# Routing of the grouped experts reordered: tokens stationary in the router product, first group gathered and split by pairs, gate steps later

## The reference, cut to the part around the change

Two layers, each a mixer followed by a mixture of 16 experts in 4 groups of 4. A token goes to one group and, there, to two experts.

## Time and profile before

| | |
|---|---|
| median time, three runs | 1169.8 us |
| the profiled execution, its time / its span | 1168.96 us / 1167.0 us |
| TensorE (PE) busy | 1098.2 us, 94% |
| VectorE (DVE) busy | 923.3 us, 79% |
| ScalarE (ACT) busy | 695.5 us, 60% |
| share of the chain that ended last: PE, DVE, issue, ACT | 74%, 10%, 8%, 5% |

### The profile page before, as it was taken

One profiled execution on the slowest core, in us unless ns is written; L12 is line 12 of the kernel. 1 busy time (PEld: TensorE's weight loads), 2 busy tenths in 40 slices (PEclk: granted clock), 3 DMA queues, 4 the chain that ended last, 5 costly groups with the idle time before them and its releaser, 6 DMA issues.

```text
span 1167.0 us, 14878 instructions
## 1 busy us (share of the span) xinstructions
PE 1098.2 (94%) x5578; PEld 918.8 (79%) x5578; DVE 923.3 (79%) x843; ACT 695.5 (60%) x611; POOL 260.9 (22%) x144
## 2 busy tenths in 40 slices
PE   2799999899999999999989989999999999999997
PEld 2797885686887887878878887988778778788786
DVE  6788575567989889899856587586788998998988
ACT  2644455444876777667645453444467776777665
POOL 0875344210003003030003277441000020300300
PEclk9999999999999999999999999999999999999999
DMA  9857888571998989889845656655459888898881
GB/s 384 358 221 302 310 324 312 190 288 64 369 329 321 367 315 337 323 322 373 301 165 211 259 236 256 251 218 226 178 197 388 301 328 337 322 365 313 334 337 55
DMA packets 46840, 332.22 MB, mean 285 GB/s; under 512 B 5185, under 2 KB 5441, under 8 KB 7105
## 3 DMA queue, kind: packets, MB, share of 16 engines
q1 hardware_dynamic: 46784, 331.48, 74.3%
HBM read 330.41 MB, written 1.05 MB: 284 GB/s over the span
## 4 chain that ended last, share of the span: by engine, by line
PE 74%; DVE 10%; issue 8%; ACT 5%; DMA 1%; POOL 1%; DVEq 0%; SPq 0%; ACTq 0%; POOLq 0%
PE ps L595 22%; PE ps L396 20%; PE ps L617 11%; PE ps L418 10%; DVE w_low L283 3%; PE ps L525 3%; ACT w_high L277 3%; DMA ring<-stream_dram 1%; PE ps L604 1%; PE ps L491 1%; PE ps L729 1%; DVE ada_acc L1111 1%; POOL ada_acc L1026 1%; DVE area L1111 1%; DVE scratch L1445 1%
## 5 line engine op out<-in xcount | busy, mean ns | idle before, releaser
L283 DVE TENSOR_TENSOR w_low<-ring,w_high 128x2048 fp32r<-128x2048 f32 x262 | 621.9, 2389 | 122.0 <-ACT w_high L277 119.9
L277 ACT CAST w_high<-ring 128x2048 fp32r<-128x2048 f32 x262 | 499.4, 1913 | 208.9 <-PE ps L595 66.1
L1026 POOL TENSOR_TENSOR ada_acc<-ada_acc,ring 128x1024 f32<-128x1024 f32 x40 | 115.2, 2881 | 292.3 <-DVE ada_acc L1111 144.0
L595 PE MATMUL ps<-w_high,h_high 128*128 128x512 f32 x512 | 161.1, 396 | 4.0 <-DVE h_low L1423 2.4
L595 PE MATMUL ps<-w_low,h_high 128*128 128x512 f32 x512 | 158.1, 390 | 0.0
L595 PE MATMUL ps<-w_high,h_low 128*128 128x512 f32 x512 | 157.9, 390 | 0.0
L1072 POOL TENSOR_TENSOR x<-x,scratch 128x512 f32<-128x512 f32 x12 | 15.3, 1301 | 500.3 <-DVE scratch L1445 500.3
L595 PEld LDWEIGHTS ps<-w_high,h_high 128*128 128x128 f32 x512 | 93.4, 188 | 24.5 <-DVE h_low L1423 2.8
L595 PEld LDWEIGHTS ps<-w_high,h_low 128*128 128x128 f32 x512 | 96.1, 188 | 20.5
L595 PEld LDWEIGHTS ps<-w_low,h_high 128*128 128x128 f32 x512 | 96.1, 188 | 20.5
L418 PE MATMUL ps<-h_high,w_high 128*128 128x256 f32 x320 | 91.5, 286 | 3.8 <-ACT area L788 3.8
(11 more groups left out here) (200 smaller groups left out, 1551.0 us busy)
## 6 DMA issues: line engine op xcount, KB each, us to landing
ring<-stream_dram SPq DMA_DIRECT2D x310, 1024.0 KB, 6.0
rows<-gate_bias_dram SPq DMA_DIRECT2D x4, 512.0 KB, 8.6
x<-x_dram SPq DMA_DIRECT2D x1, 1024.0 KB, 7.3
out_dram<-xn SPq DMA_DIRECT2D x2, 512.0 KB, 2.7
area<-decay_dist_dram SPq DMA_DIRECT2D x1, 512.0 KB, 13.5
rows<-final_g_dram SPq DMA_DIRECT2D x1, 512.0 KB, 5.0
const<-const_dram SPq DMA_DIRECT2D x1, 384.0 KB, 12.7
area<-mix_w_dram SPq DMA_DIRECT2D x1, 256.0 KB, 4.5
```

The lines of the kernel that those rows point to most:

```text
L277: act.copy(w_high[:, m % SPLIT], ring[:, n % RING]).then_inc(high_ready, 1)
L283: dve.tensor_tensor(w_low[:, m % SPLIT], ring[:, n % RING], w_high[:, m % SPLIT].bitcast(F32), ALU.subtract).then_inc(low_ready, 1)
L595: last = pe.matmul(ps[:, 2 * (e % 2) + h, :], a[:, k, 0:P], w[:, m % SPLIT, kc, h * 512:(h + 1) * 512], start=(k == 0 and i == 0), stop=(k ...
L1026: pool.tensor_tensor(acc, acc, ring[:, ADA_OF[job, kp] % RING, 1, :], ALU.add).then_inc(ada_pool, 1)
```

```diff
+COUNT_AT = SEQ + 2 * PER_GROUP
...
-            def gather(layer, g, bank):
+            def gather(layer, g, first=False):
 
                 pe.wait_ge(sel_ready, g + (5 * layer + 1))
                 for k in range(KC):
                     for t in range(TT):
-                        last = pe.matmul(ps[:, bank if k // 4 else 0, (k % 4) * P:(k % 4 + 1) * P], xn[:, t, k * P:(k + 1) * P], sel[:, t, :],
-                                         start=(t == 0), stop=(t == 1))
-                    if k % 4 == 3:
+                        last = pe.matmul(ps[:, k, 0:P] if first else ps[:, k // 4, (k % 4) * P:(k % 4 + 1) * P],
+                                         xn[:, t, k * P:(k + 1) * P], sel[:, t, :], start=(t == 0), stop=(t == 1))
+                    if first and k % 2:
+                        last.then_inc(first_done, 1)
+                    if not first and k % 4 == 3:
...
-                    last = pe.matmul(ps[0:N_EXPERTS, 4, 0:SEQ], router_w[:, k, :], h_all[:, k, :], start=(k == 0), stop=(k == KC - 1))
+                    for t in range(TT):
+                        last = pe.matmul(ps[:, 4 + t, 0:N_EXPERTS], h_all[:, k, t * P:(t + 1) * P], router_w[:, k, :],
+                                         start=(k == 0), stop=(k == KC - 1))
                 last.then_inc(logits_done, 1)
-                keep_going(7, 1)
-                pe.wait_ge(scores_by_expert, layer + 1)
-                for t in range(TT):
-                    last = pe.transpose(ps[:, 5, (t + 1) * N_EXPERTS:(t + 2) * N_EXPERTS], scratch[0:N_EXPERTS, 0, t * P:(t + 1) * P],
-                                        ident[0:N_EXPERTS, 0:N_EXPERTS])
-                last.then_inc(scores_ready, 1)
                 keep_going(7, 5)
...
-                gather(layer, 0, 3)
+                gather(layer, 0, True)
 
                 def gates_and_count():
 
                     pe.wait_ge(route_ready, layer + 1)
                     gather_gates(layer, 0)
                     for t in range(TT):
-                        last = pe.matmul(ps[:, 6, 0:GROUPS], ones[:, :], rt[:, 1, t * GROUPS:(t + 1) * GROUPS],
+                        last = pe.matmul(ps[:, 7, COUNT_AT:COUNT_AT + GROUPS], ones[:, :], rt[:, 1, t * GROUPS:(t + 1) * GROUPS],
...
-                            if s == 0:
-                                pe.wait_ge(hg_low, g * 2 + (10 * layer + 1))
-                            if s == 2:
-                                pe.wait_ge(hg_low, g * 2 + (10 * layer + 2))
+                            if first and e == 0:
+                                pe.wait_ge(first_low, 4 * layer + j + 1)
+                            if not first and s in (0, 2):
+                                pe.wait_ge(hg_low, g * 2 + (8 * layer - 1 + s // 2))
...
-                        if s == 1 and first:
+                        if s == 2 and first:
                             gates_and_count()
...
-                act.activation(scratch[0:N_EXPERTS, 0, 0:SEQ], ps[0:N_EXPERTS, 4, 0:SEQ], ACT.Sigmoid).then_inc(scores_by_expert, 1)
+                act.activation(rt[:, 15, :].rearrange("p (t e) -> p t e", t=TT), ps[:, 4:4 + TT, 0:N_EXPERTS], ACT.Sigmoid)\
+                   .then_inc(scores_by_expert, 1)
+                split_high(act, m0 + LEAD)
+
+                for p in range(4):
+                    k, at = 2 * p, 4 * layer + p + 1
+                    act.wait_ge(first_done, at)
+                    act.activation(gathered[:, k, :], ps[:, k, 0:P], ACT.Identity,
+                                   scale=mod[:, layer, 3, k:k + 1], bias=mod[:, layer, 2, k:k + 1]).then_inc(first_act, 1)
+                    act.wait_ge(first_act, at)
+                    act.wait_ge(first_dve, at)
+                    act.copy(h_high[:, k:k + 2, 0:P], gathered[:, k:k + 2, :]).then_inc(first_high, 1)
...
+                        if s or not first:
+                            split_high(act, m0 + s + LEAD, g)
...
-                gathered_up(0)
-                gathered_high(0)
...
+            split_low(dve, M_MOE[0] + LEAD - 1)
             add_output(0, GATE_ROW[0, G1])
 
             by_place = over_f[:, 12:16]
-            link(dve.tensor_scalar(by_place, iota[:, 0:GROUPS], -1.0, float(GROUPS), ALU.mult, ALU.add))
+            link(dve.tensor_scalar(by_place, iota[:, 0:GROUPS], -1.0, float(GROUPS + 1), ALU.mult, ALU.add))
+            for e in range(PER_GROUP - 1):
+                dve.memset(rt[:, 5, :].rearrange("p (g e) -> p g e", e=PER_GROUP)[:, :, e], float(PER_GROUP - 1 - e))
...
-                b = quads(BI)
-                dve.wait_ge(scores_ready, layer + 1)
-                dve.tensor_copy(r(SC), ps[:, 5, N_EXPERTS:(TT + 1) * N_EXPERTS])
-                tt(r(BI).rearrange("p (t e) -> p t e", t=TT), ps[:, 5, N_EXPERTS:(TT + 1) * N_EXPERTS].rearrange("p (t e) -> p t e", t=TT),
+                dve.wait_ge(scores_by_expert, layer + 1)
+                tt(r(BI).rearrange("p (t e) -> p t e", t=TT), r(SC).rearrange("p (t e) -> p t e", t=TT),
                    router_b.unsqueeze(1).to_broadcast([P, TT, N_EXPERTS]), ALU.add)
 
                 pairs = r(BI).rearrange("p (a b) -> p a b", b=2)
-                higher, lower = rt[:, 2, 0:2 * TT * GROUPS], rt[:, 3, 0:2 * TT * GROUPS]
-                dve.tensor_tensor(higher, pairs[:, :, 0], pairs[:, :, 1], ALU.max)
-                tt(lower, pairs[:, :, 0], pairs[:, :, 1], ALU.min)
-                h2, l2 = (a.rearrange("p (g b) -> p g b", b=2) for a in (higher, lower))
-                dve.tensor_tensor(by_group(6), h2[:, :, 0], h2[:, :, 1], ALU.max)
-                dve.tensor_tensor(by_group(7), h2[:, :, 0], h2[:, :, 1], ALU.min)
-                tt(by_group(8), l2[:, :, 0], l2[:, :, 1], ALU.max)
-                tt(by_group(7), by_group(7), by_group(8), ALU.max)
-                tt(by_group(6), by_group(6), by_group(7), ALU.add)
+                higher, both = rt[:, 2, 0:2 * TT * GROUPS], rt[:, 3, 0:2 * TT * GROUPS]
+                dve.tensor_tensor(both, pairs[:, :, 0], pairs[:, :, 1], ALU.add)
+                tt(higher, pairs[:, :, 0], pairs[:, :, 1], ALU.max)
+                h2, b2 = (a.rearrange("p (g b) -> p g b", b=2) for a in (higher, both))
+                dve.tensor_tensor(by_group(7), b2[:, :, 0], b2[:, :, 1], ALU.max)
+                tt(by_group(6), h2[:, :, 0], h2[:, :, 1], ALU.add)
+                tt(by_group(6), by_group(6), by_group(7), ALU.max)
...
+                rank_against(1)
                 dve.wait_ge(place_done, layer + 1)
-                link(dve.scalar_tensor_tensor(by_group(12), ps[:, 5, 0:TT * GROUPS], 1.0, by_group(0), ALU.add, ALU.mult))
-                link(dve.scalar_tensor_tensor(by_group(13), by_group(12), float(P) + 0.5, by_group(12), ALU.is_lt, ALU.mult))
-                link(dve.tensor_scalar(slot_of[:, :, 0:GROUPS], by_group(13).rearrange("p (t g) -> p t g", t=TT), -1.0, None, ALU.add))
-
-            def find_ranks():
-
-                b = quads(BI)
-
-                rank = quads(10)
-                for e in range(PER_GROUP):
-                    link(dve.memset(rank[:, :, e], float(PER_GROUP - 1 - e)))
-                for d in range(1, PER_GROUP):
-                    n = PER_GROUP - d
-                    c = quads(11)[:, :, 0:n]
-                    tt(c, b[:, :, 0:n], b[:, :, d:], ALU.is_ge)
-                    tt(rank[:, :, 0:n], rank[:, :, 0:n], c, ALU.subtract)
-                    tt(rank[:, :, d:], rank[:, :, d:], c, ALU.add)
+                link(dve.scalar_tensor_tensor(slot_of[:, :, 0:GROUPS], ps[:, 5, 0:TT * GROUPS].rearrange("p (t g) -> p t g", t=TT), 1.0,
+                                              by_group(0).rearrange("p (t g) -> p t g", t=TT), ALU.add, ALU.mult))
+
+            def rank_against(d):
+
+                b, rank, n = quads(BI), quads(10), PER_GROUP - d
+                before = quads(11)[:, :, 0:n]
+                if d == 1:
+                    dve.memset(rank[:, :, PER_GROUP - 1], 0.0)
+                tt(before, b[:, :, 0:n], b[:, :, d:], ALU.is_ge)
+                tt(rank[:, :, 0:n], (quads(5) if d == 1 else rank)[:, :, 0:n], before, ALU.subtract)
+                tt(rank[:, :, d:], rank[:, :, d:], before, ALU.add)
...
-                ts(r(10), r(10), 1.5, ALU.is_lt)
-                tt(quads(10), quads(10), spread(0), ALU.mult)
-                tt(r(10), r(10), r(SC), ALU.mult)
+                place = slot_of[:, :, 0:GROUPS]
+                over = by_group(1).rearrange("p (t g) -> p t g", t=TT)
+                excess = by_group(13).rearrange("p (t g) -> p t g", t=TT)
+                link(dve.scalar_tensor_tensor(r(9), r(10), 1.5, r(SC), ALU.is_lt, ALU.mult))
+                tt(quads(10), quads(9), spread(0), ALU.mult)
...
-                split_low(dve, m0 + LEAD - 1)
+                if layer:
+                    split_low(dve, m0 + LEAD - 1)
                 find_slots(layer)
                 choose(0)
-                find_ranks()
                 dve.memset(done_mark[:, 3:4], 0.0).then_inc(banks_free, 1)
```

(61 more changed lines are left out.)

## The result

The changed kernel takes 1174.54 us (median of six, 1172.26 to 1178.48) against 1169.88 us for the kernel before in the same comparison: ratio 1.0042, interval 1.0024 to 1.0060. That is 0.42% or 4.9 us slower by the ratio (the two medians lie 4.7 us apart), where 1168.4 us was forecast. The profiled execution has a span of 1172.8 us, 5.8 us more than before, and a mean granted clock of 0.987 (0.995 before).

What follows compares the result with a forecast made beforehand. TensorE was taken to bound the experts' products, after a per-layer chain over TensorE, ScalarE and VectorE: 1169.8 - 1.45 - 1.45 + 1.55 = 1168.4 us, range 1166.3 to 1170.2.

Steps and rivals of the forecast that it cites:

- the logits still end at the pace of their inputs: Router product, layer 1: the logits' end was to stay set by their inputs, while two transposes and a copy go.
- the gather 1.1 us earlier: Routing: earlier biased add (0.6 us), shorter top-two (0.27) and fused slot step (0.4, little let through) start the gather at 844.6.
- The gain per layer: Expert steps after the gather: third weight granule starts 2.65 us earlier, of which 1.45 us stay in each layer.
- The wait of TensorE for VectorE ahead of step 2: Ahead of the third weight granule: VectorE's gate steps, pairs and low half end near 855.3, stalling TensorE 1.2 us.
- The gate products behind step 2: Gate products, 1.2 us, ran before the third weight granule and now run behind it, leaving 1.45 of 2.65 us.
- The displaced low half in layer 0: Layer 0's mixer end: low half of granule 33 ahead of the output addition makes the first scaling 1.55 us later.
- The sum: Whole kernel: 1169.8 us less 1.45 us for each layer plus 1.55 us in layer 0, giving 1168.4 us.
- The rival named: Pairs' ScalarE-VectorE exchanges: third granule gains only 1.2 us, taken back by gate products; 1.55 us lost, 1171.4 us; slower's chance 0.07.

## Why the prediction was wrong

**The main cause.** The changed kernel is 0.42% slower because the router product now moves only 16 columns over each 128 by 128 set of stationary tokens, and TensorE's clock falls from 2.4 to 1.2 GHz (granted 1.00 to 0.50) in or behind it. With nothing changed but the width of the moving operand, 128 columns for 16 (nobody reads the sums of the other 112), the changed kernel took 1.0003 of the time before (interval 0.9994 to 1.0013) instead of 1.0042 (1.0024 to 1.0060), 0.39% or 4.6 us less. In the kernel before, the narrow product alone took 1.0044 (1.0032 to 1.0056) and the wide one 1.0005 (0.9996 to 1.0015), the same 4.6 us. What the fall costs is seen directly: in layer 0 of the changed kernel the product takes 5.46 us for 3.72 and the ten filler passes behind it 3.98 us for 2.4, and TensorE reaches the slots' product after VectorE is ready for it. In layer 1 the product keeps its 3.72 us, and the filler takes 4.09 us.

**The step that failed** is "the logits still end at the pace of their inputs", with the gather 1.1 us earlier that was worked out from it. In layer 0 the router product took 5.46 us instead of the 3.61 us of the old one. The gather began 10.69 us after the logits' start in layer 0 and 9.26 us after it in layer 1, where it was 9.04 us before: 1.65 and 0.22 us later. At the full clock the step holds: 3.72 us for the narrow product. The forecast took the rows' clock of 1.00 as given for a product that was not in the rows. It priced passes by their count and weight loads and put what the new shape does to the clock at nothing, without a reason, though the kernel before carries filler products in this stretch. The filler that stays comes after the narrow products and does not prevent the fall; it runs at half speed itself.

The Trainium skill, "TensorE: Matmul & The Clock Gate", Part 1, says that the clock is throttled by default, that recent activity of TensorE releases it, and that its two levels are 1.2 and 2.4 GHz. The granted 0.50 and 1.00 of this trace agree with the two levels. The section "Why this matters for your kernels" of the same page in the Trainium skill asks for no long idle gaps between bursts of products. The fall here came without one: TensorE read as busy for every microsecond of 272 to 277 us at 0.50, and ahead of the product in layer 0 it had idled only for 1.15, 0.30 and 0.15 us. That idle is not the cause either. With 128 moving columns the same 1.15 us stood there and the clock held; with the low half of the weight granule put back in its old place the 1.15 us were gone and the clock fell all the same. So the busy column did not show what was missing.

**The gain per layer: near the forecast once the clock holds, by two misses that cancel.** Forecast was a gather 1.1 us earlier, the third weight granule (step 2) 2.65 us earlier and the fourth (step 3) 1.45 us earlier in each layer. With the wide product, the only kernel in which all of the change is there and the clock stays full, the gather came 1.13 and 0.94 us sooner after the logits, step 2 2.16 and 2.26 us sooner, and step 3 1.36 and 1.44 us sooner. The wait of TensorE for VectorE ahead of step 2 was forecast at 1.2 us and measured 1.7 to 1.8 us, in each layer of every kernel that splits the first group by pairs. The gate products behind step 2 were forecast at 1.2 us and took 0.80 and 0.82 us. The first miss loses about what the second gives back.

**The displaced low half in layer 0: right, slightly oversized.** VectorE now makes the low half of a weight granule ahead of the output addition. Forecast was a loss of 1.55 us; the logits start 7.90 us after the mixer's last granule instead of 6.62, 1.28 us more. With it put back the distance is 6.61 us. In the kernel whose router product was as before, its return took the time from 1169.82 to 1167.51 us, 2.3 us, of which its traces show 1.27.

**The sum.** Forecast was -1.45, -1.45 and +1.55 us. In the profile of the changed kernel step 3 came 3.01 us later after the logits in layer 0 (1.6 us of it from a second fall of the clock, in step 2) and 0.32 us sooner in layer 1; with the 1.28 us of the low half that is 3.97 us slower. With a wide router product the parts give -1.4, -1.4 and +1.3 us, 1.5 us faster; it measured 1.0003, with an interval from 0.7 us faster to 1.5 us slower. The same holds for the wide product alone in the kernel before: 1.06 us sooner by its two stretches, 1.0005 measured. With the router product back as it was the stretches give 0.75 us faster and the time was 1.0015; with the low half back too, 2.0 us and 0.9993. So by the medians about 1 to 2.5 us more than the changed stretches show are lost elsewhere in each of these four. The stretches that no kernel changed spread as widely in the eight profiles: the mixer of layer 1 took 239.6 to 243.8 us, and the end of the span came 4.4 to 6.3 us after the start of VectorE's last scaling. The clock also falls in the mixers, by different lengths from one execution to the next. Whether the earlier arrival moves the mean of these is open, as one trace of each kernel cannot tell.

**The rival named** in the prediction, that the pairs' exchanges between ScalarE and VectorE would leave the third granule a gain of only 1.2 us, is not what happened: it came 2.16 and 2.26 us sooner, and without the router's and the low half's change the same pairs took 0.9993 (0.9984 to 1.0001) of the time before.

## What to carry to other kernels

Before a product is turned round, ask what its new moving width does to TensorE's clock, above all in a stretch that already carries filler products. Two forms that take the same time at the full clock (3.72 and 3.81 us here) can leave different clocks behind them. Where the moving operand has few columns, widening it with neighbouring data can cost almost nothing (0.09 us for 32 passes here), and it kept the clock in this case. Work put into another engine's idle time is free only if it ends before what that engine waits for.

## What the runs showed of the hardware

- A run of 32 passes of 16 moving columns, back to back and shown as busy, had a fall to 1.2 GHz in it or right behind it in five of the six routing stretches profiled with it (granted 0.68, 0.69 or 0.82 from logits to gather); the same 32 passes with 128 columns had none in four.
- The fall doesn't come in every execution: the kernel before with the narrow product alone ran from 1167.19 to 1174.02 us, and its profile, of the fastest one, shows the fall in one layer of two.
- The same two passes of 512 columns took 1.05 us at 1.2 GHz and 0.62 us at 2.4 GHz. Behind the same wait of 1.7 to 1.8 us ahead of step 2 the clock fell in one of ten stretches, layer 0 of the changed kernel; that fall is the 1.6 us by which its step 2 was longer there (5.23 us to the start of step 3, against 3.6 us in the others).
